# The row maximum moved from a third score pass into a row of the second one, in a hybrid decoder step

## The diff under test

The negated maxima no longer form a diagonal. They are gathered in `nmax`, turned by TensorE in two halves of a group (`turn_max`, 128 by 16 to 16 by 128), copied by VectorE to `nmaxT`, and placed by DMA in two rows of a new operand `qmx`, whose own half holds a DMA copy of the high queries and whose other half is zero but for those rows. `k2` has a row of ones there and no low keys in that half. So the second pass adds the maximum and the third is gone. The staging of the next group starts at step 0 of a group (3 before) and the row passes at step 5 (8 before). `qmx` takes the place of `xT`, so cache rows of kind 3 are loaded after the loop instead of before it. In the stretch ahead of the loop, four of the eight compressed-branch products come after some row passes. Some semaphores of other stages are merged. The diff, cut:

```diff
--- before.py
+++ after.py
@@ -67,6 +67,7 @@
 LAG = 3
+T_MAX = 15
 T_SUM, T_TURN, T_CMP, T_SOFT, T_ON = 2, 10, 11, 12, 8
@@ -203,7 +204,7 @@
             over = Region(w_off + b * 2 * CHUNK * 4, w_off + (b + 1) * 2 * CHUNK * 4)
-            qst.append(over(f"qst{b}", [P, R, SEQ], F32R))
+            qst.append(over(f"qst{b}", [P, QT, R, P], F32R))
             k1.append(over(f"k1_{b}", [P, 2, SEQ], F32R))
@@ -214,13 +215,16 @@
         obuf = [over(f"obuf{b}", [P, R, SEQ]) for b in range(2)]
-        dm = [over(f"dm{b}", [P, R, P], F32R) for b in range(3)]
+        nmaxT = [[over(f"nmaxT{b}{a}", [4 * R, P]) for a in range(2)] for b in range(2)]
+        nmax = over("nmax", [P, 2, 2, 2, 2, R])
+        over.off += 3 * size([P, R, P]) - 4 * size([P, P]) - size([P, 2, 2, 2, 2, R])
         kvc_off = over.off
...
         rnorm = [over(f"rnorm{b}", [P, SEQ // 32]) for b in range(2)]
-        nmax = over("nmax", [P, 2, QT, 2, R])
+        over = Region(base, w_off)
+        qmx = [over(f"qmx{b}", [P, QT, R, P], F32R) for b in range(2)]
         over = Region(h_off, h_off + size([P, R, SEQ]))
@@ -434,6 +437,20 @@
+        def half(j):
+            return slice(j * DH, (j + 1) * DH)
+        def max_row(g, br):
+            return (1 - g % 2) * DH + 32 * br
+        def max_rows(eng, g, a):
+            eng.wait_ge(nmax_out, 2 * g + a + 1)
+            for br in range(2):
+                o = max_row(g, br)
+                row = qmx[g % 2][o:o + 1, 2 * a:2 * a + 2, :, :].bitcast(F32).rearrange("o q r x -> o (q r) x")
+                eng.dma_start(row, nmaxT[g % 2][a][br * 8:br * 8 + 8, :]).then_inc(qmx_max[a], 16)
         @block.sync
@@ -557,13 +574,20 @@
             rows(0, range(NS))
-            sp.wait_ge(x_kept, 16)
-            rows(3, range(NS))
             sp.wait_ge(out_written, 16 * STATE_OUTS)
...
             wk = w_nsa_out[0].rearrange("(kt p) n -> p kt n", p=P)
+            def own_q(eng, g):
+                eng.wait_ge(q_hi, 4 * g + 2)
+                if g >= 2:
+                    eng.wait_ge(scores_done, 2 * NT * (g - 1))
+                h = slice(g % 2 * DH, (g % 2 + 1) * DH)
+                eng.dma_start(qmx[g % 2][h, :, :, :].bitcast(F32), qst[g % 2][h, :, :, :].bitcast(F32)).then_inc(qmx_q, 16)
             for u in range(2 * GROUPS):
+                if u % 2 == 0 and u // 2 + 1 < GROUPS:
+                    own_q(sp, u // 2 + 1)
                 sp.wait_ge(o_evac, 4 * u + 4)
@@ -584,6 +608,8 @@
+            sp.wait_ge(scores_done, STEPS)
+            rows(3, range(NS))
             sp.wait_ge(on_added, 2 * GROUPS)
@@ -717,6 +743,19 @@
                 nc.gpsimd.memset(vst[b][:, :, :, DH:P], 1.0).then_inc(v_staged, 1)
+            pool.wait_ge(x_kept, 16)
+            pool.wait_ge(v_staged, 2)
+            for b in range(2):
+                if b:
+                    pool.wait_ge(qmx_clear, 4)
+                other = slice((1 - b) * DH, (2 - b) * DH)
+                nc.gpsimd.memset(qmx[b][other, :, :, :].bitcast(F32), 0.0).then_inc(qmx_clear, 1)
+                nc.gpsimd.memset(k2[b][other, :, :].bitcast(F32), 0.0).then_inc(qmx_clear, 1)
+                pool.wait_ge(qmx_clear, 4 * b + 2)
+                for br in range(2):
+                    o = max_row(b, br)
+                    nc.gpsimd.memset(k2[b][o:o + 1, br, :].bitcast(F32), 1.0).then_inc(qmx_clear, 1)
+            pool.wait_ge(qmx_clear, 8)
             pool.wait_ge(kv_evac, 12)
@@ -750,12 +789,9 @@
-        def half(j):
-            return slice(j * DH, (j + 1) * DH)
         def max_step(n):
-            return 8 + n * 12 // 16
+            return 5 + n * 10 // 16
@@ -899,8 +935,8 @@
                 if n < 2:
-                    dst = qst[b][half(j), 2 * n:2 * n + 2, :]
-                    src = qT[half(j), 4 * f + 2 * n:4 * f + 2 * n + 2, 0:SEQ]
+                    dst = qst[b][half(j), :, 2 * n:2 * n + 2, :]
+                    src = qT[half(j), 4 * f + 2 * n:4 * f + 2 * n + 2, 0:SEQ].rearrange("p r (q x) -> p q r x", x=P)
                 else:
@@ -915,6 +951,9 @@
                     stage_hi(0, n // 2 - 1)
+                if n == 4:
+                    act.wait_ge(q_hi, 2)
+                    act.dma_start(qmx[0][half(0), :, :, :].bitcast(F32), qst[0][half(0), :, :, :].bitcast(F32)).then_inc(qmx_q, 16)
             for ft in range(KT):
@@ -923,6 +962,10 @@
                 nc.scalar.activation(onH[:, ft, 0:SEQ], onT[:, ft, :], ACT.Copy).then_inc(on_hi, 1)
+            act.wait_ge(qmx_clear, 8)
+            for a in range(2):
+                max_rows(act, 0, a)
@@ -949,7 +992,11 @@
                             .then_inc(o_evac, 1)
-                g, n = t // (2 * NT) + 1, t % (2 * NT) - 3
+                if t < LAST and t % (2 * NT) == T_MAX - 3:
+                    max_rows(act, t // (2 * NT) + 1, 0)
+                if t < LAST and t % (2 * NT) == T_MAX + 1:
+                    max_rows(act, t // (2 * NT) + 1, 1)
+                g, n = t // (2 * NT) + 1, t % (2 * NT)
                 if g < GROUPS and 0 <= n < 4:
@@ -1380,14 +1426,16 @@
                 b, f, j = g % 2, g // 2, g % 2
-                dve.wait_ge(q_hi, 4 * g + min(n, 2) + 1)
+                if n == 3:
+                    return
+                dve.wait_ge(q_hi, 4 * g + n + 1)
                 if n < 2:
                     c = slice(2 * n, 2 * n + 2)
-                    nc.vector.tensor_tensor(qst[b][half(1 - j), c, :],
-                                            qT[half(j), 4 * f + 2 * n:4 * f + 2 * n + 2, 0:SEQ],
-                                            qst[b][half(j), c, :].bitcast(F32), ALU.subtract).then_inc(q_lo, 1)
+                    q = qT[half(j), 4 * f + 2 * n:4 * f + 2 * n + 2, 0:SEQ].rearrange("p r (q x) -> p q r x", x=P)
+                    nc.vector.tensor_tensor(qst[b][half(1 - j), :, c, :], q, qst[b][half(j), :, c, :].bitcast(F32),
+                                            ALU.subtract).then_inc(q_lo, 1)
                 else:
-                    nc.vector.tensor_tensor(k2[b][half(j if n == 2 else 1 - j), :, :], keys_of(half(j), f),
+                    nc.vector.tensor_tensor(k2[b][half(j), :, :], keys_of(half(j), f),
                                             k1[b][half(j), :, :].bitcast(F32), ALU.subtract).then_inc(q_lo, 1)
@@ -1406,18 +1454,17 @@
                 dve.wait_ge(max_mm, n + 1)
-                nc.vector.reduce_max(nmax[:, g % 2, qi, :, h], src, AX.X, negate=True).then_inc(nmax_done, 1)
-            def diagonal(i):
-                g, br, qi = i // (2 * QT), i // QT % 2, i % QT
-                dve.wait_ge(nmax_done, 16 * g + 4 * qi + 4)
-                if i >= 3:
-                    dve.wait_ge(scores_done, tiles_through(i - 3))
-                full = [P, R, P]
-                nc.vector.tensor_tensor(dm[i % 3][:, :, :], ident[:, :].unsqueeze(1).to_broadcast(full),
-                                        nmax[:, g % 2, qi, br, :].unsqueeze(2).to_broadcast(full), ALU.mult)\
-                    .then_inc(dm_ready, 1)
+                a = qi // 2
+                if g >= 2:
+                    dve.wait_ge(nmax_turned, 2 * (g - 2) + a + 1)
+                nc.vector.reduce_max(nmax[:, g % 2, a, :, qi % 2, h], src, AX.X, negate=True).then_inc(nmax_done, 1)
+            def turned_max(g, a):
+                dve.wait_ge(nmax_turned, 2 * g + a + 1)
+                if g >= 2:
+                    dve.wait_ge(qmx_max[a], 32 * (g - 1))
+                nc.vector.tensor_copy(nmaxT[g % 2][a][:, :], E[0:4 * R, 3 - 2 * a, 384:512]).then_inc(nmax_out, 1)
@@ -1447,8 +1494,8 @@
                 row_max(n)
-                if n == 3:
-                    diagonal(0)
+                if n % 8 == 7:
+                    turned_max(0, n // 8)
             dve.wait_ge(cmp_evac, KT)
@@ -1530,14 +1577,16 @@
                     g, br, qi, kt, i = tile_of(t)
-                    if kt == 0 and i + 1 < STEPS // NT * QT:
-                        diagonal(i + 1)
                     if g + 1 < GROUPS:
-                        if 4 <= t % (2 * NT) < 8:
-                            stage_lo(g + 1, t % (2 * NT) - 4)
+                        if 1 <= t % (2 * NT) < 5:
+                            stage_lo(g + 1, t % (2 * NT) - 1)
                         for n in range(16):
...
                                 row_max(16 * (g + 1) + n)
+                                if n == 7:
+                                    turned_max(g + 1, 0)
+                        if t % (2 * NT) == T_MAX:
+                            turned_max(g + 1, 1)
                 u, n = (t - 16) // NT, (t - 16) % NT
@@ -1900,14 +1949,16 @@
                 pe.wait_ge(tile_free[m], 1 + C_NSA)
-            for ft in range(KT):
+            def cmp_tile(ft):
                 if ft >= 4:
...
-            pe.wait_ge(kv_evac, 12)
-            pe.wait_ge(kvs_evac, 3)
+            def turn_max(g, a):
+                pe.wait_ge(nmax_done, 16 * g + 8 * a + 8)
```

(72 more changed lines are left out.)

## The program it belongs to

```python
def _masked_probs(s, mask):
    s = jnp.where(mask, s, NEG)
    m = jnp.max(s, axis=-1, keepdims=True)
    p = jnp.where(mask, jnp.exp(s - m), 0.0)
    return p / jnp.maximum(jnp.sum(p, axis=-1, keepdims=True), TINY)

def _win_attn(qg, q_pos, kw, vw, k_pos):
    s = jnp.einsum('btgrd,bkgd->bgrtk', qg, kw).astype(jnp.float32) * SCALE
    ...
    p = _masked_probs(s, mask)
    return jnp.einsum('bgrtk,bkgd->btgrd', p, vw)
```

## Baseline

| what | number |
|---|---|
| median of 3 runs | 1219.8 us (1218.04 to 1223.8) |
| the profiled execution: its own time, its span | 1221.18 us, 1219.5 us |
| mean granted TensorE clock | 0.983 |
| busy over the span: PE, DVE, ACT, POOL | 95%, 41%, 30%, 38% |
| first and last start of the score passes (lines 1944 to 1946) | 509 us, 682 us |
| idle of ScalarE's exponentials (L940), waiting for the last score pass | 102 us over 80 |
| DVE busy in 580 to 590, 590 to 600, 600 to 610 us | 9.95, 8.53, 9.32 of 10 us |
| DMA engines' busy share in 490 to 500, 500 to 510 us | 0.80, 0.98 |
| issue to landing: sums, rows_b, rnorm_d | 2.1, 4.7, 1.4 us |

### One profiled run, no edit

The page is one execution under the profiler, slowest core; times in us unless marked ns, Lnnn a source line. Parts: engine busy times, 40 slices in busy tenths (PEclk is TensorE's granted clock), DMA queues, the critical chain, the costliest instruction groups (busy, mean ns, idle before and its releaser), DMA issues.

```text
span 1219.5 us, 20891 instructions
## 1 busy us (share of the span) xinstructions
PE 1153.8 (95%) x8574; PEld 1058.1 (87%) x8574; DVE 503.9 (41%) x646; ACT 371.6 (30%) x497; POOL 466.5 (38%) x257
## 2 busy tenths in 40 slices
PE   6899999999999999898999989999999999999996
PEld 5899999999999988565564559999999999999994
DVE  5585673143311231767974634453233233200115
ACT  5112443232211123444433422343232232222211
POOL 5332544655534331115611134343443443444440
PEclk9899999999999999998999989999999999999997
DMA  5432127323632310850013473323323223222201
GB/s 182 153 101 70 52 67 227 101 70 107 191 104 69 103 41 1 278 165 18 18 36 110 144 278 105 105 72 102 104 69 103 94 78 103 84 80 96 95 26 70
DMA packets 108785, 124.10 MB, mean 102 GB/s; under 512 B 10478, under 2 KB 102662, under 8 KB 107455
## 3 DMA queue, kind: packets, MB, share of 16 engines
q1 hardware_dynamic: 105544, 118.61, 31.0%
q10 hardware_dynamic: 3191, 4.80, 1.2%
HBM read 111.38 MB, written 16.17 MB: 105 GB/s over the span
## 4 chain that ended last, share of the span: by engine, by line
PE 76%; issue 13%; POOL 5%; DVE 4%; DMA 2%; ACT 1%; SPq 0%; POOLq 0%; DVEq 0%; ACTq 0%
PE D L1695 54%; PE E L1695 6%; PE D L1958 5%; POOL w_lo L695 4%; PE D L1944 2%; PE D L1946 1%; PE D L1945 1%; DVE nmax L1409 1%; DMA w_raw<-in_w_in 1%; PE E L1929 1%; PE E L1972 1%; PE D L1906 1%; DMA slot<-in_cache_win 1%; PE E L1924 0%; DVE yT L1050 0%
## 5 line engine op out<-in xcount | busy, mean ns | idle before, releaser
L695 POOL TENSOR_TENSOR w_lo<-w_raw,w_hi 128x1024 fp32r<-128x1024 f32 x164 | 402.9, 2479 | 546.9 <-ACT w_hi L773 528.0
L773 ACT ACTIVATE w_hi<-w_raw 128x1024 fp32r<-128x1024 f32 x164 | 164.1, 1049 | 300.9 <-PE D L1695 243.8
L1695 PE MATMUL D<-hH,w_hi 128*128 128x260 f32 x1152 | 235.1, 285 | 7.7 <-POOL w_lo L695 5.5
L1695 PE MATMUL D<-hH,w_lo 128*128 128x260 f32 x1152 | 234.0, 285 | 0.0
L1695 PE MATMUL D<-hL,w_hi 128*128 128x260 f32 x1152 | 233.7, 285 | 0.0
L1695 PEld LDWEIGHTS D<-hH,w_hi 128*128 128x128 f32 x1152 | 179.6, 191 | 8.3 <-POOL w_lo L695 5.7
L1695 PEld LDWEIGHTS D<-hH,w_lo 128*128 128x128 f32 x1152 | 179.7, 191 | 0.0
L1695 PEld LDWEIGHTS D<-hL,w_hi 128*128 128x128 f32 x1152 | 179.3, 190 | 0.0
L1695 PE MATMUL D<-onH,w_lo 128*128 128x260 f32 x816 | 164.5, 283 | 0.0
L1695 PE MATMUL D<-onH,w_hi 128*128 128x260 f32 x816 | 164.3, 282 | 0.0
L1695 PE MATMUL D<-onL,w_hi 128*128 128x260 f32 x816 | 164.2, 283 | 0.0
(11 more groups left out here) (353 smaller groups left out, 1563.2 us busy)
## 6 DMA issues: line engine op xcount, KB each, us to landing
w_raw<-in_w_in SPq DMA_DIRECT2D x64, 512.0 KB, 5.0
w_raw<-in_w_ffn_in SPq DMA_DIRECT2D x44, 512.0 KB, 4.1
slot<-in_cache_kv SPq DMA_DIRECT2D x64, 128.0 KB, 2.8
w_raw<-in_w_ffn_out SPq DMA_DIRECT2D x16, 512.0 KB, 4.1
rows_b<-rnorm_d SPq DMA_DIRECT2D x8, 512.0 KB, 4.7
w_raw<-in_w_nsa_out SPq DMA_DIRECT2D x8, 512.0 KB, 9.2
slot<-in_cache_win SPq DMA_DIRECT2D x16, 256.0 KB, 4.8
w_raw<-in_w_o SPq DMA_DIRECT2D x8, 512.0 KB, 4.0
```

Of the source, the lines that this page charges most:

```text
L695: nc.gpsimd.tensor_tensor(wl[b][:, x], raw[b][:, x], wh[b][:, x].bitcast(F32), ALU.subtract)\
L773: nc.scalar.activation(wh[b][:, x], raw[b][:, x], ACT.Copy).then_inc(hi_done, 1)
L1695: ins = mm(out2[:, a, 0:HALF], lhsT, rhs[:, a * HALF:(a + 1) * HALF], start=first, stop=last)
```

## On the chip

Faster: a run takes 1.0% less time than it did.

The changed kernel took 1207.5 us (median of 6 runs, 1206.9 to 1212.9) where the kernel before took 1220.6 us (6 runs, 1218.0 to 1223.8). The ratio is 0.9899 with a 95% interval of 0.9877 to 0.9922, that is 12.3 us less (1220.6 x 0.0101); the two medians alone differ by 13.1 us, and the traces by 14.0 us of span (1219.5 and 1205.5). The ratios of the experiments are taken against the kernel before measured beside them: 1223.5 us (14 runs), and 1220.8 us (7 runs) for the one with both left out and the one without the first placing.

What follows compares the result with a forecast made beforehand. The prediction took TensorE to set the loop's pace, with VectorE the second limit. Its sum: 1219.8 - 18.4 (passes) - 3 (VectorE) - 2 (reordering) + 3 (placing) + 1.5 (cache rows) + 1 (ScalarE) = 1202 us, range 1192 to 1214.

Steps and rivals of the forecast that it cites:

- The third pass is on the path in all 80 steps: In the loop, TensorE's 80 passes against the diagonal, 0.23 us each, all set the time; removing them saves 18.4 us.
- VectorE's 34 us of saved work: In the loop, dropping 32 diagonals and four low-key copies from VectorE ends few of some 20 us of stalls; 3 us net gain.
- Staging and row passes earlier in a group: In the loop, they meet the previous branch's scaling on VectorE; TensorE waits some 3 us in each of three groups.
- ScalarE's staging against shorter steps: In the loop, ScalarE's staging against the shorter steps costs about 1 us.
- Placing the last maxima of the first group: Before step 3, last maxima are turned, copied and placed by DMA while DMA engines are 0.98 busy; about 3 us lost.
- The reordered products ahead of the loop: Ahead of the loop, the four reordered compressed-branch products give back about 2 us.
- Cache rows loaded after the loop: After the loop, the late cache-row loads overlap the decode scores; 1 to 2 us lost at most, 1.5 in the sum.
- The other side: Placing waits 6 us or more in each of four groups, clock falls; 30 us loss against 23 gain, 1227 us; slower 0.06.

## Afterwards

### Why the prediction was right in direction and range, and where its sum was off

The prediction said 1202 us in a range of 1192 to 1214, and the measured time was 1207.5. Its expected gain of 17.8 us was 5.5 us too large. That the number came so near is in part luck: two terms for the loop missed in opposite directions, and the other large miss stands ahead of the loop.

- *The third pass is on the path in all 80 steps, 18.4 us.* This step failed. The price of a pass was right: a step without waits or other work went from 1.55 to 1.32 us. But with the pass alone taken out of the kernel before, it took 9.5 us less (1212.0 us), not 18.4. VectorE held the middle of the loop: in the second group of 20 steps nothing was gained (50.5 against 49.9 us). TensorE only waited longer there, for the next group's low parts (6.56 instead of 5.58 us) and for a row maximum (3.08 instead of 2.15 us), at a granted clock of 0.56 and 0.70 around these waits. The other three groups gave 10.4 us. Part of VectorE's lateness in the second group stands beside GpSimd's work (last section).
- *VectorE's 34 us of saved work bring 3 us net.* This step failed the other way. With the 32 diagonals alone taken out, and all passes kept, the kernel took 8.5 us less. The two errors met: with the pass and the diagonals both out, and nothing of the new form put in, it took 18.2 us less, and its loop was 20.9 us shorter, against some 20 that the prediction's terms make for the loop. **The main cause of the measured gain is this pair: the pass on TensorE (9.5 us) and the diagonals on VectorE (8.5 us), about half each, of a loop in which the two engines hold each other up in turn.** The changed kernel's loop became 21.0 us shorter, but it began 6.1 us later.
- *Staging and row passes earlier in a group make TensorE wait some 3 us in each of three groups, and shorten old stalls.* The old stall did shrink, from 5.58 to 1.45 us; the new waits were smaller than said: at the first row passes 1.45 and 1.74 us in two groups. Against the kernel with pass and diagonals simply left out, the changed one was 4.3 us faster in the second group and 2.1 us slower in the third. It was also 2.1 us slower in the first, with a granted clock of 0.72 and 0.77 in 510 to 530 us; with the first group's placing left out, that clock was 1.00 and the 2.1 us were gone. So the loops were equally long (151.7 and 151.9 us), but by a loss from the start and not because the rest was worth nothing.
- *ScalarE's staging against shorter steps costs about 1 us.* Not isolated. TensorE's waits for ScalarE to move the attention output out of its bank rose from 0.6 to 2.3 us in the loop, which is of that size.
- *Placing the last maxima of the first group, ahead of step 3, costs about 3 us.* The size was near, the place not: step 0 already waited, 3.42 us in one execution and 3.97 us in another, because ScalarE issues all placings behind its eviction of the last products. Its price with the clock behind it was 3.8 us in the trace: with the first group's placing left out the last step came that much earlier.
- *The reordered products ahead of the loop (four of the eight compressed-branch products moved behind row passes) give back 2 us.* This step failed, in sign. The row passes began 1.2 us sooner, but TensorE idled for the low parts, the granted clock fell to 0.87 and 0.79 where it had been 1.00, and the products held up the placing. With all eight products put back in front, the first score pass came 3.9 us earlier in the trace (511.20 against 515.10) and the last one 3.6 us. The kernel took 1205.1 us with them in front, beside 1210.8 us for the changed kernel measured again, though the intervals overlap. With the placing it is where the sum lost most: the two terms made a loss of 1 us ahead of the loop, and the loop began 6.1 us later. The parts overlap (the placing waited for the products), so 3.8 and 3.6 us do not add.
- *Cache rows loaded after the loop lose 1 to 2 us.* Not to be seen: from the start of the last step to the end of the span, the four traces with the late rows have 537.2 to 538.7 us, the four without them 537.7 to 538.9 us.
- *The other side: the placing waits behind other transfers for 6 us or more in each of four groups.* It did not come: in the last three groups no score pass waited for a placing, and ahead of the loop, with the DMA engines 0.98 and 0.80 busy, the placing that step 0 waited for took 2.51 us from issue to landing.

### What to carry to other kernels

Where two engines take turns at ending the waits of a loop, the price of an operation in an undisturbed step bounds what its removal brings; test each part alone and both together before crediting one. Before moving independent work of TensorE behind a dependent stretch, ask what it was filling: here eight products covered VectorE's staging, and with half of them elsewhere the clock fell and the loop began later. A transfer whose data is ready early is only early if nothing unrelated stands before it in its engine's order.

### What the runs showed of the hardware

The granted clock was below 1.00 around TensorE's long waits (0.80 around the wait of 5.58 us, 0.56 around 6.56 us), but the length of a wait alone does not tell: in the changed kernel ten microseconds at 0.87 and ten at 0.79 go with 1.36 us of idling ahead of the loop, while the wait of 1.45 us inside the loop left the clock at 1.00. The cost of a fall lies in the steps behind. In the changed kernel's first group the timeline has, at the lower level (1.2 GHz),

```profile
515.67 0.63 PE L2006 MATMUL D<-qmx,k 128*128 128x512 f32 x1
...
516.09 0.63 PE L2005 MATMUL D<-qst,k 128*128 128x512 f32 x1
```

0.42 us from start to start, where the upper level has 0.23 to 0.24 us. The Trainium skill, in "TensorE: Matmul & The Clock Gate", section "Wait — 56ns, not 53.3ns?", gives 427 ns and 216 ns for 512 columns at 1.2 and 2.4 GHz; the trace agrees with the first and is 15 to 25 ns above the second.

Some of VectorE's operations took up to seven times as long while GpSimd multiplied cache rows. Timeline of the kernel before, where the wait of 5.58 us arose:

```profile
559.38 6.34 POOL L714 TENSOR_TENSOR slot<-slot,wc_tok 128x512 f32<-128x512 f32 x4
...
559.87 2.29 DVE L1390 TENSOR_TENSOR k<-kT,k 64x1024 fp32r<-64x1024 f32 x1
...
562.08 1.22 DVE L1426 TENSOR_SCALAR sums<-sums 128x16 f32<-128x16 f32 x1
...
564.56 2.23 DVE L1390 TENSOR_TENSOR k<-kT,k 64x1024 fp32r<-64x1024 f32 x1
...
566.90 0.55 PE L1924 MATMUL E<-k,qst 128*128 128x256 f32 x1 [5.58 <-issue]
```

The median of the low-key copy is 1.22 us and that of the small scaling 0.17 us; beside GpSimd's products they took 2.29, 2.23 and 1.22 us. The multiplication behind the scaling took 0.90 us (median 0.17 us), the reciprocal between them its usual 0.25 us. Against the medians these four longer operations make 3.9 us, an estimate of the share that GpSimd's products had in the 5.58 us. The changed kernel has both cases within one trace: the scaling took 1.24 us beside GpSimd's products (564.37 us) and 0.17 us without them (604.49 us). There the low-key copy of the loop's second group, which the change moved to an earlier step, took 1.22 us at 560.08 us, before the products began at 564.29 us. This fits the 4.3 us that the changed kernel gained in that group against the kernel with pass and diagonals left out, where the last low-key copy took 2.23 us beside the products and TensorE waited 4.87 us.

The Trainium skill, in "GPSIMD Engine Reference", section "1. Specifications", says that GpSimd shares its SBUF interfaces with VectorE, with contention for VectorE's instructions that have two inputs there or run in a 2-port mode. The trace agrees for the copy and the multiplication, which have two; the scaling has one, and no view shows in which mode it ran. No run here took GpSimd's work away, so the cause stays argued.
